# Alternating the order of the wide and the narrow matmul from one output tile to the next

**Profile.** One profiled execution on the slowest core, in us unless ns is written; L12 is line 12 of the kernel. 1 busy time (PEld: TensorE's weight loads), 2 busy tenths in 40 slices (PEclk: granted clock), 3 DMA queues, 4 the chain that ended last, 5 costly groups with the idle time before them and its releaser, 6 DMA issues. The chain is left out here.

```text
span 2582.2 us, 38647 instructions
## 1 busy us (share of the span) xinstructions
PE 2508.3 (97%) x15268; PEld 2229.8 (86%) x15268; DVE 1784.5 (69%) x2243; ACT 1279.0 (50%) x1612; POOL 95.1 (4%) x71
## 2 busy tenths in 40 slices
PE   7999989999999999889999999999899999999997
PEld 7999978888888888778888888889788888888886
DVE  7997488765776577697787766664775565665655
ACT  5444565544554455555555444444544444444443
POOL 2000110000000000110000000001100000000002
PEclk9999999999999999999999999999999999999998
DMA  8564545555555555445455555655455555555552
GB/s 266 165 195 147 180 147 184 190 186 189 179 195 180 195 187 188 147 140 170 154 172 168 176 180 185 189 180 195 131 196 189 186 183 191 181 190 182 187 188 82
DMA packets 304381, 459.24 MB, mean 178 GB/s; under 512 B 11392, under 2 KB 152960, under 8 KB 304256
## 3 DMA queue, kind: packets, MB, share of 16 engines
q1 hardware_dynamic: 304112, 457.39, 54.5%
q10 hardware_dynamic: 144, 0.13, 0.0%
HBM read 455.39 MB, written 2.10 MB: 177 GB/s over the span
## 5 line engine op out<-in xcount | busy, mean ns | idle before, releaser
L1509 DVE TENSOR_TENSOR w_lo<-raw,w_hi 128x1024 fp32r<-128x1024 f32 x862 | 1056.2, 1228 | 743.0 <-ACT w_hi L981 742.0
L981 ACT ACTIVATE w_hi<-raw 128x1024 fp32r<-128x1024 f32 x862 | 909.5, 1058 | 1017.1 <-PE ps L621 843.9
L619 PE MATMUL ps<-h_split,w_hi 128*128 128x512 f32 x3840 | 1363.0, 399 | 29.7 <-DVE h_split L1512 25.6
L621 PE MATMUL ps<-h_split,w_lo 128*128 128x256 f32 x3840 | 1078.9, 281 | 0.0
L619 PEld LDWEIGHTS ps<-h_split,w_hi 128*128 128x128 f32 x3840 | 723.9, 189 | 209.2 <-issue 17.3
L621 PEld LDWEIGHTS ps<-h_split,w_lo 128*128 128x128 f32 x3840 | 728.3, 190 | 0.2
L619 PE MATMUL ps<-act_split,w_hi 128*128 128x512 f32 x1872 | 661.4, 398 | 2.7 <-DVE scaled L1509 2.6
L621 PE MATMUL ps<-act_split,w_lo 128*128 128x256 f32 x1872 | 526.1, 281 | 0.0
L619 PEld LDWEIGHTS ps<-act_split,w_hi 128*128 128x128 f32 x1872 | 352.3, 188 | 89.5 <-DVE scaled L1509 2.9
L621 PEld LDWEIGHTS ps<-act_split,w_lo 128*128 128x128 f32 x1872 | 354.3, 189 | 0.0
L628 PE MATMUL ps<-h_split,w_hi 128*128 128x256 f32 x544 | 155.7, 286 | 13.3 <-DVE w_lo L1509 13.3
(11 more groups left out here) (237 smaller groups left out, 1825.8 us busy)
## 6 DMA issues: line engine op xcount, KB each, us to landing
raw<-w_up SPq DMA_DIRECT2D x152, 1024.0 KB, 5.1
raw<-w_in SPq DMA_DIRECT2D x114, 1024.0 KB, 5.3
raw<-w_down SPq DMA_DIRECT2D x108, 1024.0 KB, 5.0
raw<-w_out SPq DMA_DIRECT2D x32, 1024.0 KB, 5.0
raw<-w_in SPq DMA_DIRECT2D x18, 512.0 KB, 5.9
raw<-w_branch_m SPq DMA_DIRECT2D x8, 1024.0 KB, 5.4
raw<-w_branch_a SPq DMA_DIRECT2D x8, 1024.0 KB, 5.5
x<-xT SPq DMA_DIRECT2D x4, 512.0 KB, 9.5
```

The source lines that it names most:

```text
L619: nc.tensor.matmul(ps[:, bank, :], w_hi[:, slot, cols], rhs[:, k, :], start=(k == 0), stop=False)
L621: last = nc.tensor.matmul(ps[:, bank, T:2 * T], w_lo[:, slot, cols], rhs[:, k, 0:T], start=False, stop=(k == pieces * kn - 1))
L981: nc.scalar.activation(w_hi[:, n.slot(SPLIT_SLOTS), :], raw[:, slot, half:half + 1024], ACT.Copy).then_inc(hi_ready, 1)
L1509: return nc.vector.tensor_tensor(out, a, b, op)
```

**Starting point.**

| what | before |
| --- | --- |
| time, median of three runs | 2588.61 us |
| the profiled execution's own time | 2583.99 us |
| its span in the profile | 2582.2 us |
| PE (TensorE matmul) busy | 2508.3 us, 97% |
| PEld (weight load) busy | 2229.8 us, 86% |
| DVE (VectorE) busy | 1784.5 us, 69% |
| ACT (ScalarE) busy | 1279.0 us, 50% |
| mean granted TensorE clock | 0.991 |
| data moved by DMA | 459.24 MB, 178 GB/s |

**Computes.**

```python
u = h @ w_in[l]                                    # first block: 2048 x 4352
y = jnp.concatenate([y_a, y_b, y_c], axis=-1) @ w_out[l]
up = h @ w_up                                      # 2048 x 11264
return (jax.nn.silu(gate) * val) @ w_down          # 5632 x 2048
...
proj = jnp.einsum('bsd,dc->bsc', xn, w_in[l])      # second block
y_m = jnp.einsum('bsc,cd->bsd', h_m, w_branch_m[l])
y_a = jnp.einsum('bsc,cd->bsd', h_a, w_branch_a[l])
mix_out = jnp.einsum('bsd,de->bse', merged, w_out[l])
u = jnp.square(jax.nn.relu(jnp.einsum('bsd,df->bsf', hn, w_up[l])))
y = jnp.einsum('bsf,fd->bsd', u, w_down[l])        # 8192 x 2048
```

**Change tried.** In tiles with an odd `t`, other than at the first `k` of a chunk, the narrow matmul goes ahead of the wide one. Where a piece ran wide, narrow, wide, narrow, wide, narrow, it now runs wide, narrow, narrow, wide, wide, narrow, and so on. At `k == 0` the wide one stays first, as it is the one that starts the bank's sum. The number of matmuls, their operands and their banks stay as they are.

```diff
                     for t, bank in enumerate(banks):
                         cols = slice((kk * across + t) * 128, (kk * across + t + 1) * 128)
-                        nc.tensor.matmul(ps[:, bank, :], w_hi[:, slot, cols], rhs[:, k, :],
-                                         start=(k == 0), stop=False)
-                        last = nc.tensor.matmul(ps[:, bank, T:2 * T], w_lo[:, slot, cols], rhs[:, k, 0:T],
-                                                start=False, stop=(k == pieces * kn - 1))
+                        first, end = k == 0, k == pieces * kn - 1
+                        if t % 2 and not first:
+                            nc.tensor.matmul(ps[:, bank, T:2 * T], w_lo[:, slot, cols], rhs[:, k, 0:T],
+                                             start=False, stop=False)
+                            last = nc.tensor.matmul(ps[:, bank, :], w_hi[:, slot, cols], rhs[:, k, :],
+                                                    start=False, stop=end)
+                        else:
+                            nc.tensor.matmul(ps[:, bank, :], w_hi[:, slot, cols], rhs[:, k, :],
+                                             start=first, stop=False)
+                            last = nc.tensor.matmul(ps[:, bank, T:2 * T], w_lo[:, slot, cols], rhs[:, k, 0:T],
+                                                    start=False, stop=end)
                 last.then_inc(piece_used, 1)
```

**Outcome.** New time over old: 0.9959, so close to no change.

The changed kernel takes 2572.64 us (median of 10 runs, 2571.87 to 2574.78). Beside it the kernel before took 2586.91 us (median of 10 runs, 2572.15 to 2590.64). The ratio is 0.9959 with a 95% interval of 0.9941 to 0.9977: faster by 0.4%. The two ranges already hold the clue to the cause: the kernel before spreads over 18 us, the changed one over 3 us.

The account below looks back on a forecast made before the run. TensorE was taken to bound the kernel where the change acts. Two tiles summed to 0.24 + 0.12 + 0.11 + 0.24 = 0.71 us against 0.70, equal within rounding, so the forecast was 2588 us, range 2562 to 2606 us.

Parts of the forecast that it names:

- likeliest case: Whole kernel: no change, 2588 us, as two tiles cost 0.71 us against 0.70; chance 0.40 within 0.2%.
- a dearer narrow to narrow: Turned tiles: narrow to narrow costs 5 ns more than narrow to wide, adding 13 us, 2602 us; slower had chance 0.28.
- a bank that costs: After a wide matmul: narrow adding to the same bank costs; wide to wide takes 17 ns less, 45 us in all, 2544 us.
- TensorE bounds the kernel there: Where the change acts: 5712 pairs at 0.35 us fill 2000 us, with only 29.7 and 2.7 us idle ahead.
- The change turns about 2650 pairs of tiles: About half the tiles, without the first k: estimated 2650 pairs whose transitions are replaced, with no matmul removed or added.
- A weight load of 189 ns is hidden behind a narrow matmul as well as it will be: Load ahead of a wide matmul: recorded with 189 ns, yet the wide one starts 0.11 us after a narrow one.
- Time goes by columns, whatever stands ahead: Steps between matmuls: 256 columns cost about 0.12 us in either stage, 512 about 0.24, whatever stands ahead.
- The other side: Faster outcome, by the same-bank cost after a wide matmul: up to 45 us, a third likelier; faster had chance 0.32.
- 2588 us as the starting point: Whole kernel: the time forecast for no change, with 2602 us on the slower side and 2544 us on the faster.

Follow-up runs that it names:

- two and two: Kernel before, edited so that tiles go in pairs, wide, wide, narrow, narrow for two banks, then the next two: 2569.03 us, ratio 0.9971.
- four and four: Kernel before, edited so that for each k all wide matmuls of the piece come first, then all narrow ones: 2579.01 us, ratio 0.9999.
- turned every four tiles: Changed kernel, edited to turn the order of wide and narrow from one k to the next instead of tile to tile: 2582.78 us, ratio 1.0019.
- narrow first: Changed kernel, edited to run narrow ahead of wide in all tiles other than at the first k: 2589.32 us, ratio 1.0037.

**Why the prediction was right in range and wrong in its likeliest case.**

The main cause of the measured 0.4% is that the new order takes TensorE out of a choice between two paces. With strictly alternating matmuls of 512 and 256 columns (a tile is one of each), each long stretch between two stalls runs at 347 or at 353 ns a tile, with the granted clock at 1.00 in both. In the profiled execution of the kernel before, the stretches with 767, 671 and 1919 tiles ran at 353, those with 495 and 687 at 347. With the changed order all five ran at 349 to 350 ns, in both of its profiles. That makes 11.2 us over these stretches (1595.9 to 1584.7 us), and the span fell by 11.4 us. A second profile of the unchanged kernel had other stretches at 353 ns and a span 14.8 us shorter, of which the tiles that changed pace explain 14.6 us.

So the gain is over an average of the kernel before, not over its best: that one has taken from 2567.05 to 2593.51 us in 69 runs (median 2577.59 us), the changed one from 2569.97 to 2574.78 us in 20 (median 2572.4 us). The best runs of the old order are some 3 us below the best of the new one. The 14 us between the two medians of ten runs are in good part the luck of the draw. In a second comparison the medians were 2575.45 and 2571.8 us, and over all runs they differ by some 5 us, 0.2%, just where the prediction drew its line between no change and faster.

That the time lay in the range of 2562 to 2606 us is partly luck too. Both of the ways by which the prediction let the time move, a dearer narrow to narrow and a bank that costs, are not what moved it.

- *TensorE bounds the kernel there, each nanosecond of a pair counts.* Right in the long stretches. Elsewhere not all of it counts: over the whole trace the steps from one matmul's start to the next that hold no stall fell by 17.7 us and the span by 11.4 us, as those with a stall were 6.2 us longer.
- *The change turns about 2650 pairs of tiles.* Right: 1796 + 868 = 2664.
- *A weight load of 189 ns is hidden behind a narrow matmul as well as it will be.* Nothing spoke against it: two narrow matmuls in turn start 114.7 ns apart on average, with a load of 188 to 191 ns in the mean for each, in the changed order.
- *Time goes by columns, whatever stands ahead; two tiles cost 0.71 us against 0.70.* This is the step that failed, and with it the likeliest case, no change at 2588 us. The price of a wide and a narrow matmul was read from one place, 1500 us, and taken for the price everywhere. That place was in the slower rhythm, 353 ns a tile; at 900 us the same instructions took 347 ns. The order does matter: two tiles take 697 ns in the new one, against 707 or 693 ns in the old. Of the four new steps, wide to wide was thought to be 0.24 us and measured 233 ns, narrow to narrow 0.12 us and measured 115 ns.
- *Narrow to narrow may cost 5 ns more than narrow to wide (13 us slower).* Wrong: 114.7 against 116.1 ns in the changed kernel. The difference between 0.11 and 0.12 us was in part rounding: before the change, narrow to wide takes 117 ns at the slower pace, and each step between matmuls of 256 columns near 2545 us 120 ns. The row with 0.12 us came from this stage with matmuls of 256 columns alone, another succession with a pace of its own.
- *The other side: adding to the bank just written costs, and up to 45 us go.* The side was right, the mechanism was not. The 17 ns that were to be saved are not in the rows: from 1497 to 1731 us the step after a wide matmul is 236.6 ns and that after a narrow one 116.7 ns, so the surplus over twice the narrow one is 3 ns (20 ns by the rounded 0.24 and 0.11 us). With the narrow matmul ahead in every tile, so that no narrow one follows the wide one of its own bank, the kernel took 2589.3 us and not less. With wide, wide, narrow, narrow, which parts them as well, it took 2569.0 us. Both orders part them and came out 20 us apart, so this meeting in one bank does not set the pace.
- *2588 us as the starting point.* A weak footing: three runs within 3 us looked like a kernel that repeats, and the next seven reached down to 2572 us.

What sets the two paces inside TensorE, and why a stretch takes one or the other after a stall, stays open. The order of tiles and banks does not: at 353 ns the steps repeat after three tiles in pieces of four. Nor is it enough to break the alternation: four wide and four narrow matmuls in turn run at 350 to 351 ns a tile, two and two at 348, and why is open as well.

**What to carry to other kernels.**

Where an engine runs for hundreds of microseconds without a stall, count its instructions in several such windows, and in two executions, before a price is read from any of them: one code can have two paces. When a kernel's runs spread more than those of its variants, look for such a pace first, and compare a change with the whole spread and not with one median. Where matmuls of two sizes strictly alternate, try two and two, on the chip; how a succession runs was not to be summed from single steps of another.

**What the runs showed of the hardware.**

- Alternating matmuls of 512 and 256 columns, each with a load of its own, have at least two stable paces at a granted clock of 1.00 (2.4 GHz): 347 and 353 ns a tile, the faster in two patterns of steps. Each lasted through 1900 tiles without a stall.
- Orders of the same matmuls: two and two 348 ns a tile, the change 349 to 350, four and four 350 to 351, turned every four tiles 351 to 352, narrow first 352 to 353. Their runs spread over 2 to 3 us each; strict alternation with wide first spread over up to 25.
- A wide matmul after a wide one starts 233 ns later on average, in all long stretches of the changed kernel. The Trainium skill, page "TensorE: Matmul & The Clock Gate", section "Wait — 56ns, not 53.3ns?", gives the start-to-start distance of matmuls back to back at the full clock as the columns over 2.4 GHz plus about 2.5 ns, 215.7 ns for 512 columns. This case's trace does not agree: 233 ns, with a weight load ahead of each matmul; the measurement decides here.
